# Two transformer layers on one core: masks kept in memory, and lone weight units loaded by one 1 MB transfer in place of two halves

## The chip, the cores and the metric

The kernel runs on one core of one Trainium2 chip. A core has TensorE (PE in the rows; PEld is its loading of weights), VectorE (DVE), ScalarE (ACT), GpSimd (POOL) and SyncE (SP). Here SP issues nearly all the transfers, ACT and POOL a few. The metric is the time of one execution in microseconds (us) on the device; less is better. Three runs were timed and one more was profiled.

## The reference, cut to what matters

One inference step of a decoder of two layers, for a prompt of 256 tokens and 8 sequences of 4 new tokens, T = 288 columns in all. Each layer normalizes x, projects it by one wide matrix, runs three branches on the columns, joins them and adds them back:

```python
h = rmsnorm(x, pre)                        # 2048 wide
z, xbc, dt, q, k, v, ... = split(h @ w_in)
a = ssd_branch(z, xbc, dt, ...)            # 4 groups of 8 heads: conv, scan over 2 chunks, gated norm
b = attention(rope(q), rope(k), v, window=128, sinks)   # 16 query heads, 4 key/value heads, masked
c = short_conv(B, C, h_in)                 # B * conv3(C * h_in)
x = x + rmsnorm(concat(a, b, c) @ w_out, post)
x = x + sigmoid(x @ ple_gate) * (p[i] @ ple_proj)
```

Beside x it returns, for each layer, the new keys and values (the old ones moved on by 4), convolution rows and scan states. All numbers are fp32.

## The kernel before

**Weights.** A weight unit is a block of 2048 by 128 numbers, 1 MB, held as 128 partitions of 16 blocks of 128 columns. A layer has 142: 4 in a preamble (two of keys, K0 and K1, then two of values), 4 groups of 22 (k = 0 to 21), 32 for the output projection, 2 for the per-layer embedding and 16 for its gate. Each unit is two halves of 512 KB, and half h has number 2u or 2u+1. Most units run alone; K0 and K1, the first four units of the output and the first three of the gate run side by side, half against half (`SIDE_BY_SIDE`).

A half passes through three rings of six slots, `RAW`, `WHI` and `WLO`. SP loads it (`load_unit`, L372) into `RAW` as soon as TensorE has used up the half six before it (`halves_used`, which TensorE raises after each half). ACT makes a rounded copy in `WHI` (`split_hi`, L806), DVE the remainder in `WLO` (`split_lo`, L1190), and TensorE computes three products for each of the 16 blocks: hi by hi (L473), lo by hi (L474), hi by lo (L475), into a bank of 288 columns. A unit is 48 such matmuls. Units that run alone alternate between two main banks; TensorE waits until the bank is free again (`bank_free`).

**What sets the order.** Each engine's program is written out by hand, and each runs in order. In iteration k of a group ACT first takes unit k out of its bank where that is its task, then makes two splits, and only then goes on:

```python
def split_after(u):
    split_hi(2 * u + 5)      # second half of unit u+2
    split_hi(2 * u + 6)      # first half of unit u+3
```

DVE does the same with 2u+4 and 2u+5. ACT's later work in an iteration: at k = 5 a convolution step and the exponentials of the attention scores (L989 to L997), at k = 6 and others tanh (L912), at k = 8 the first convolution rows (L964 to L968), tanh and four copies of the turned probabilities (L1006), at k = 13 a convolution and its tanh. DVE takes these on: at k = 6 the denominators (L1366, L1368) and probabilities (L1455), at k = 13 the activated values (L1481). TensorE turns the probabilities (L563), multiplies them by the values (L572 to L574) and, at other places, turns the activated values (L683). ACT's group norm and the new states (L541) stand at a group's change. In the gate part ACT makes three splits (L806) ahead of tanh (L1150); DVE adds (L1623, L1625).

**Preamble.** K0 and K1 run side by side in both main banks, with the step sizes' columns (L514 to L516) beside them. Then the value units use the same two banks, so TensorE waits there until ACT has swapped the halves of K (L815) and DVE has rotated it (`rotate`, L1220 to L1223). ACT copies the values (L853), stores K to `kout` (L874), moves the old cache (`kold`, `vold`, L894, L895) and stores the values (L884, L885).

**SP, group by group.** After the load of unit 1 (unit 2 in group 0), SP waits for the last group's end and for the state's store (`s1_stored`), reads the group's keys back from `kout` (`KCUR`, L408), the cached keys (`KC`, L409) and the masks by ten transfers (`MSK`, L410, L412, L415), and only then goes on loading weights. `MSK` shares memory with other work of the same iteration, and so it is loaded anew in each group. After unit 3 it loads the values (L419 to L422).

## Time and profile before

| | |
|---|---|
| median of 3 runs | 2180.59 us (2180.2 to 2182.91) |
| the profiled execution | 2181.6 us |
| its span, first to last instruction | 2179.8 us |
| TensorE busy | 2062.8 us, 95% of the span |
| DVE busy | 1387.8 us, 64% |
| ACT busy | 1081.5 us, 50% |
| POOL busy | 62.1 us, 3% |
| HBM traffic over the span | 169 GB/s |

An engine that is busy for the whole span sets its length; where one is busy for 95%, what is left are its waits, which a view lists by line and by the instruction that ended them. The chain that ended last is followed back from the last instruction. The granted clock (PEclk) is TensorE's, 1.00 for 2.4 GHz and 0.50 for 1.2 GHz; its mean over the span was 0.979. In a timeline each line is a group of like instructions in a row, with the start of the first and the time until the last one's end, and in brackets how long its engine had been idle and what released it.

### The profile page before, as it was taken

Reading aid. Unit: us, or ns where it says so; the run is one execution under the profiler, and the core shown is the slowest. Engines: PE = TensorE matmul, PEld = TensorE weight load, DVE = VectorE, ACT = ScalarE, POOL = GpSimd, SP = SyncE. Lnnn points to the kernel's source line nnn. Section 1 sums busy time; section 2 is a strip of 40 time slices with the busy share of each in tenths; the row PEclk is TensorE's granted clock in tenths of the full one; section 3 lists DMA queues with packets and bytes.
Section 4 is the critical chain, followed back from the end, with each engine's and each line's share of the span. In section 5 each row is a group of like instructions: output and inputs, shape, how many; then the busy total and the mean of one; then the engine's idle time right before and its main releaser. Section 6 shows DMA issues by size and latency. Waiting matters only on the chain.

```text
span 2179.8 us, 39335 instructions
## 1 busy us (share of the span) xinstructions
PE 2062.8 (95%) x15582; PEld 1993.2 (91%) x15582; DVE 1387.8 (64%) x2339; ACT 1081.5 (50%) x2151; POOL 62.1 (3%) x141
## 2 busy tenths in 40 slices
PE   4899999999989999999968999999999999999999
PEld 4799899899989989999968998998998998999999
DVE  4567676677667774347554677676766777644575
ACT  4556455446455553345444564564554465433543
POOL 0000000001001000000000000000000010000000
PEclk9999999999999999999989999999999999999999
DMA  5654464455365455554536545644644553655544
GB/s 189 185 179 146 144 215 153 159 177 176 115 203 187 130 195 182 178 177 150 165 118 199 181 135 179 195 138 148 214 150 160 178 175 122 210 176 182 168 155 150
DMA packets 121279, 367.25 MB, mean 168 GB/s; under 512 B 31144, under 2 KB 37096, under 8 KB 119656
## 3 DMA queue, kind: packets, MB, share of 16 engines
q1 hardware_dynamic: 108464, 332.73, 47.4%
q10 hardware_dynamic: 12488, 29.65, 3.8%
q8 instruction: 123, 2.02, 0.4%
q0 software_dynamic: 144, 2.36, 0.3%
q14 instruction: 60, 0.49, 0.1%
HBM read 336.75 MB, written 32.01 MB: 169 GB/s over the span
## 4 chain that ended last, share of the span: by engine, by line
PE 85%; DVE 6%; ACT 2%; DMA 2%; SPq 1%; DVEq 1%; issue 1%; ACTq 1%
PE main L473 26%; PE main L475 25%; PE main L474 25%; DMA raw<-wts 2%; DVE wlo L1190 1%; PE yb L592 1%; DVE conv_sum L1428 1%; PE yo L607 1%; PE yo L596 1%; PE t L683 1%; ACTq L824 1%; DVEq L1602 1%; DVE y_or_x L1604 0%; SPq L415 0%; PE a L582 0%
## 5 line engine op out<-in xcount | busy, mean ns | idle before, releaser
L473 PE MATMUL main<-h_hi,whi 128*128 128x288 f32 x3952 | 1194.8, 302 | 65.1 <-DVE work L1220 28.6
L474 PE MATMUL main<-h_lo,whi 128*128 128x288 f32 x3952 | 1178.0, 298 | 0.0
L475 PE MATMUL main<-h_hi,wlo 128*128 128x288 f32 x3952 | 1174.1, 297 | 0.0
L1190 DVE TENSOR_TENSOR wlo<-raw,whi 128x1024 fp32r<-128x1024 f32 x568 | 692.0, 1222 | 450.1 <-ACT whi L806 436.1
L473 PEld LDWEIGHTS main<-h_hi,whi 128*128 128x128 f32 x3952 | 752.8, 190 | 85.6 <-DVE work L1220 32.0
L806 ACT ACTIVATE whi<-raw 128x1024 fp32r<-128x1024 f32 x568 | 576.7, 1053 | 378.9 <-DMA raw<-wts 210.9
L474 PEld LDWEIGHTS main<-h_lo,whi 128*128 128x128 f32 x3952 | 754.1, 191 | 3.2 <-issue 1.9
L475 PEld LDWEIGHTS main<-h_hi,wlo 128*128 128x128 f32 x3952 | 755.3, 191 | 0.0
L1428 DVE SCALAR_TENSOR_TENSOR conv_sum<-conv_in,gpar_sb,conv_sum 128x312 f32<-128x312 f32 x144 | 90.2, 626 | 113.8 <-ACT conv_sum L968 105.8
L475 PE MATMUL main<-yssd_hi,wlo 128*128 128x288 f32 x512 | 151.7, 296 | 0.0
L473 PE MATMUL main<-yssd_hi,whi 128*128 128x288 f32 x512 | 151.5, 296 | 0.0
L474 PE MATMUL main<-yssd_lo,whi 128*128 128x288 f32 x512 | 149.7, 292 | 0.0
L912 ACT ACTIVATE tanh<-main 128x288 f32<-128x288 f32 x64 | 26.3, 410 | 168.8 <-PE main L475 168.7
L474 PEld LDWEIGHTS main<-yssd_lo,whi 128*128 128x128 f32 x512 | 97.4, 190 | 0.1
L473 PEld LDWEIGHTS main<-yssd_hi,whi 128*128 128x128 f32 x512 | 96.2, 188 | 0.1
L475 PEld LDWEIGHTS main<-yssd_hi,wlo 128*128 128x128 f32 x512 | 96.1, 188 | 0.0
L964 ACT ACTIVATE conv_in<-conv_state_in 128x24 f32<-128x24 f32 x48 | 11.0, 228 | 162.5 <-PE main L475 162.5
L1341 DVE SCALAR_TENSOR_TENSOR work<-tanh,main 128x288 f32<-128x288 f32 x64 | 28.9, 452 | 93.4 <-ACT tanh L912 93.4
L1084 ACT ACTIVATE conv_sum<-main 128x288 f32<-128x288 f32 x32 | 13.1, 410 | 117.9 <-PE main L475 117.9
L1692 POOL COPY short_state_out<-conv_in 128x2 f32<-128x2 f32 x16 | 11.4, 711 | 1312.6 <-DVE conv_in L1408 1312.6
L815 ACT ACTIVATE work<-main 32x288 f32<-32x288 f32 x80 | 32.1, 401 | 30.4 <-PE main L475 29.3
L1313 DVE TENSOR_TENSOR work<-work,decay_last 128x512 f32<-128x512 f32 x64 | 43.8, 685 | 1.5
(272 smaller groups left out, 1754.6 us busy)
## 6 DMA issues: line engine op xcount, KB each, us to landing
raw<-wts SPq DMA_DIRECT2D x568, 512.0 KB, 3.7
work<-s_t SPq DMA_DIRECT2D x32, 512.0 KB, 5.3
ssm_s<-work ACTq DMA_DIRECT2D x8, 2048.0 KB, 8.8
y_or_x<-xs SPq DMA_DIRECT2D x16, 288.0 KB, 4.3
xs<-y_or_x ACTq DMA_DIRECT2D x2, 2016.0 KB, 7.6
y_or_x<-x SPq DMA_DIRECT2D x4, 576.0 KB, 6.1
xs<-y_or_x POOLq DMA_DIRECT2D x1, 2304.0 KB, 7.6
work<-kc_t SPq DMA_DIRECT2D x8, 256.0 KB, 4.0
```

Of the source, the lines that this page charges most:

```text
L473: mm(out, w_hi, x_hi_, start=start, stop=False)
L474: mm(out, w_hi, x_lo_, start=False, stop=False)
L475: return mm(out, w_lo, x_hi_, start=False, stop=stop)
L592: last = mm(YB.t[64 * r:64 * r + 64, c * P:c * P + w], XDT[0:w, c, h * HD:(h + 1) * HD], m[0:w, c * P:c * P + w], start=True, stop=True)
L596: mm(YO.t[:, 0:P], S0[:, i * P:(i + 1) * P], XC[:, 1, P:2 * P], start=True, stop=True)
L806: fn(WHI[h % RING][:, :], RAW[h % RING][:, :], ACT.Copy).then_inc(hi_done, 1)
L815: last = fn(dst[a:a + 32, :], src[b:b + 32, 0:T], ACT.Copy)
L912: fn(TH[n % 2][:, 0:w], src, ACT.Tanh, scale=0.5).then_inc(th_ready, 1)
L1190: return tt(dst, raw, hi.bitcast(F32), ALU.subtract)
L1313: tt(stv, stv, DEC[:, :, 1 + b:2 + b].to_broadcast([P, HG, HD]), ALU.mult)
L1341: stt(dst, TH[n % 2][:, 0:T], 1.0, main[:, 0:T], ALU.add, ALU.mult).then_inc(th_used, 1)
L1428: last = stt(s[:, :], f[:, j:j + CW], GP[:, G_CW + 4 * t + j:G_CW + 4 * t + j + 1], s[:, :], ALU.mult, ALU.add)
```

## The change

Units that run alone are loaded by one transfer of 1 MB. The six slots of `RAW` become parts of one tensor, `RAW_ALL`, and the transfer fills two neighbours. SP waits until TensorE has used up the whole unit that lay there; the splits of both halves wait for the whole transfer. Units that run side by side are still loaded by halves. Where ACT and DVE make their splits in the groups, the output and the gate is as before.

The masks have a tensor of their own and are loaded once, by POOL, at the program's start. In the preamble the value units go to the banks `YB` and `YO`; the splits are put ahead of the swaps and rotations; group 0's keys are copied from memory on the core in place of `kout`; the stores to `kout` and `vout` move from ACT to SP, and `kold` and `vold` from ACT to SP at iteration 8 of group 1. Some work buffers share memory in another way; for that, the output part waits for the last state's store at its sixth row in place of the eighth.

```diff
         raw_names = ExitStack()
-        RAW = [raw_names.enter_context(nc.sbuf_tensor(f"raw{i}", [P, HALF], F32)) for i in range(RING)]
+        RAW_ALL = raw_names.enter_context(nc.sbuf_tensor("raw", [P, RING * HALF], F32))
+        RAW = [RAW_ALL[:, i * HALF:(i + 1) * HALF] for i in range(RING)]
...
-        WK_N = 15360
+        MSK = sb("masks_sb", 3 * P + P + NSM)
+        WK_N = 14816
...
-        YB, YO = Bank("yb", 1, 5, 3), Bank("yo", 1, 6, 2)
+        YB, YO = Bank("yb", 2, 5, 3), Bank("yo", 2, 6, 2)
...
+        loads, landed = [0] * RING, []
+        for h in range(2 * NUNITS):
+            if run_of(h // 2)[1] > 1 or h % 2 == 0:
+                loads[h % RING] += 1
+                landed.append((h % RING, 16 * loads[h % RING]))
+            else:
+                landed.append(landed[-1])
         def slot_landed(h):
-            return raw_landed[h % RING], 16 * (h // RING + 1)
+            s, n = landed[h]
+            return raw_landed[s], n
...
         def _(sp):
             def load_unit(u):
+                if run_of(u)[1] == 1:
+                    s = 2 * u % RING * HALF
+                    if 2 * u + 1 >= RING:
+                        sp.wait_ge(halves_used, 2 * u + 1 - RING + 1)
+                    sp.dma_start(RAW_ALL[:, s:s + UNIT], wts[half_source(2 * u)[0]]).then_inc(raw_landed[2 * u % RING], 16)
+                    return
                 for h in (2 * u, 2 * u + 1):
                     if h >= RING:
...
                     for k in range(GRP_U):
                         load_unit(gunit(L, g, k))
-                        if k == (1 if g else 2):
+                        if g == 0 and k == 1:
+                            sp.wait_ge(k_ready, L * 2 + 2)
+                            for i in range(2):
+                                sp.dma_start(kout[L, 2 * i:2 * i + 2].rearrange("h d n -> (h d) n"), KTT[:, i, :]).then_inc(k_stored, 16)
+                        if g == 0 and k == 3:
+                            sp.wait_ge(v_tok, L * 2 + 2)
+                            for i in range(2):
+                                for h in range(2):
+                                    v_h = VT[:, i, :].rearrange("p (c h d) -> p c h d", c=3, h=2)[:, :, h, :]
+                                    sp.dma_start(vout[L, 2 * i + h, 0:NPR].rearrange("(c p) d -> p c d", p=P), v_h[:, 0:2]).then_inc(v_stored, 16)
+                                    sp.dma_start(vout[L, 2 * i + h, NPR:T], v_h[0:NSM, 2]).then_inc(v_stored, 16)
+                        if g == 1 and k == 8:
+                            sp.dma_start(kold[L], kc_t[L].rearrange("g d (b w) -> (g d) b w", w=P)[:, :, NS:P]).then_inc(old_copied, 16)
+                            sp.dma_start(vold[L], vc_t[L][:, NS:P, :]).then_inc(old_copied, 16)
+                        if k == 1:
                             if L + g > 0:
                                 sp.wait_ge(y_sq, it(L, g - 1, 3, 2))
                             sp.wait_ge(s1_stored, L * (G * 16) + g * 16 + 16)
-                            sp.wait_ge(k_stored, L * 32 + 32)
-                            sp.wait_ge(tok_ready, L + 1)
+                            if g > 0:
+                                sp.wait_ge(k_stored, L * 32 + 32)
                             for r in range(2):
-                                sp.dma_start(KCUR[64 * r:64 * r + 64, :], kout[L, g]).then_inc(att_in, 16)
+                                sp.dma_start(KCUR[64 * r:64 * r + 64, :], kout[L, g] if g else KTT[0:64, 0, :]).then_inc(att_in, 16)
                             sp.dma_start(KC[0:64, :], kc_t[L, g]).then_inc(att_in, 16)
-                            sp.dma_start(MSK[:, 0:3 * P], masks[:, 0:3 * P]).then_inc(msk_in, 16)
-                            new = masks[0:NSM, NMASK - NSM:NMASK].unsqueeze(1).to_broadcast([NSM, 4, NSM])
-                            sp.dma_start(MSK[:, 4 * P:4 * P + NSM], new).then_inc(msk_in, 16)
-                            own = masks[0:NS, 3 * P:4 * P].unsqueeze(1).to_broadcast([NS, 4, P])
-                            for b in range(NB):
-                                sp.dma_start(MSK[16 * b:16 * b + 16, 3 * P:4 * P], own).then_inc(msk_in, 16)
-                        if k == 3:
+                        if k == (3 if g else 5):
...
-                for k in (2, 3):
-                    project(unit(L, k), k % 2, fill(L, k % 2, k // 2))
+                for k, bk in ((2, YB), (3, YO)):
+                    wait(bk.free, bk.in_pre(L, 0))
+                    for n in range(KT):
+                        wait_half(unit(L, k), n)
+                        last = product(bk.t[:, 0:T], unit(L, k), n, HHI, HLO, n, n == 0, n == KT - 1)
+                        if n % 8 == 7:
+                            last.then_inc(halves_used, 1)
+                    pe.sem_inc(bk.full, 1)
                 def turn_values(i):
                     bk = (YB, YO)[i]
                     wait(v_ready, L * 2 + (i + 1))
-                    wait(bk.free, bk.in_pre(L, 0))
+                    wait(bk.free, bk.in_pre(L, 1))
...
-                for k in range(PRE_U):
-                    act.wait_ge(halves_used, used(unit(L, k)))
-                    if k < 2:
-                        swap(KSW[:, k, :], MAIN[k % 2]).then_inc(k_swapped, 1)
-                    else:
-                        fn(VTT[:, k - 2, :], MAIN[k % 2][:, 0:T], ACT.Copy).then_inc(v_ready, 1)
-                        act.drain().then_inc(bank_free[k % 2], 1)
-                    split_after(unit(L, k))
+                def keep_values(i):
+                    bk = (YB, YO)[i]
+                    act.wait_ge(halves_used, used(unit(L, 2 + i)))
+                    fn(VTT[:, i, :], bk.t[:, 0:T], ACT.Copy).then_inc(v_ready, 1)
+                    act.drain().then_inc(bk.free, 1)
+                first_half = 2 * unit(L, 0)
+                for h in (5, 6, 7):
+                    split_hi(first_half + h)
+                act.wait_ge(halves_used, used(unit(L, 1)))
+                for k in range(2):
+                    swap(KSW[:, k, :], MAIN[k]).then_inc(k_swapped, 1)
+                for k in range(4):
+                    split_hi(first_half + 8 + k)
                     if k == 0:
...
                         act.wait_ge(dt_u, L + 1)
                         fn(DTC[0:32, :], DTU[0:32, :], ACT.Ln).then_inc(dt_ln, 1)
                     if k == 1:
+                        keep_values(0)
+                    if k == 2:
                         act.wait_ge(ac_ready, L + 1)
                         fn(AC3[0:32, :], AC0[0:32, :], ACT.Copy).then_inc(ac_hi, 1)
...
-                    if k == 2:
-                        for i in range(2):
-                            act.wait_ge(k_ready, L * 2 + (i + 1))
-                            act.dma_start(kout[L, 2 * i:2 * i + 2].rearrange("h d n -> (h d) n"), KTT[:, i, :]).then_inc(k_stored, 16)
+                    if k == 3:
+                        keep_values(1)
+                        split_hi(first_half + 12)
                 def store_values(i):
                     bk = (YB, YO)[i]
-                    act.wait_ge(bk.full, bk.in_pre(L, 0))
+                    act.wait_ge(bk.full, bk.in_pre(L, 1))
                     fn(VT[:, i, 0:2 * P], bk.t[:, 0:2 * P], ACT.Copy)
                     fn(VT[0:NSM, i, 2 * P:3 * P], bk.t[0:NSM, 2 * P:3 * P], ACT.Copy).then_inc(v_tok, 1)
-                    act.wait_ge(v_tok, L * 2 + (i + 1))
-                    for h in range(2):
-                        v_h = VT[:, i, :].rearrange("p (c h d) -> p c h d", c=3, h=2)[:, :, h, :]
-                        act.dma_start(vout[L, 2 * i + h, 0:NPR].rearrange("(c p) d -> p c d", p=P), v_h[:, 0:2]).then_inc(v_stored, 16)
-                        act.dma_start(vout[L, 2 * i + h, NPR:T], v_h[0:NSM, 2]).then_inc(v_stored, 16)
                     act.drain().then_inc(bk.free, 1)
                 def keep_steps():
...
                     act.drain().then_inc(T0.free, 1)
-                act.dma_start(kold[L], kc_t[L].rearrange("g d (b w) -> (g d) b w", w=P)[:, :, NS:P]).then_inc(old_copied, 16)
-                act.dma_start(vold[L], vc_t[L][:, NS:P, :]).then_inc(old_copied, 16)
...
-                    if i == 7:
+                    if i == 5:
...
-                for k in range(PRE_U):
-                    split_after(unit(L, k))
-                    if k < 2:
-                        dve.wait_ge(k_swapped, L * 2 + (k + 1))
-                        rotate(KTT[:, k, :], KSW[:, k, :], MAIN[k], k).then_inc(k_ready, 1)
-                    if k == 0:
-                        step_sizes()
+                first_half = 2 * unit(L, 0)
+                for h in (4, 5, 6, 7):
+                    split_lo(first_half + h)
+                for k in range(2):
+                    dve.wait_ge(k_swapped, L * 2 + (k + 1))
+                    rotate(KTT[:, k, :], KSW[:, k, :], MAIN[k], k).then_inc(k_ready, 1)
+                step_sizes()
+                for k in range(4):
+                    split_lo(first_half + 8 + k)
...
-                                dve.wait_ge(msk_in, it(L, g, 10, 9) * 16)
+                                dve.wait_ge(msk_in, 160)
...
             pool.dma_start(xs[0], YX[:, 0:KT * T]).then_inc(x_slab0, 16)
+            pool.dma_start(MSK[:, 0:3 * P], masks[:, 0:3 * P]).then_inc(msk_in, 16)
+            new = masks[0:NSM, NMASK - NSM:NMASK].unsqueeze(1).to_broadcast([NSM, 4, NSM])
+            pool.dma_start(MSK[:, 4 * P:4 * P + NSM], new).then_inc(msk_in, 16)
+            own = masks[0:NS, 3 * P:4 * P].unsqueeze(1).to_broadcast([NS, 4, P])
+            for b in range(NB):
+                pool.dma_start(MSK[16 * b:16 * b + 16, 3 * P:4 * P], own).then_inc(msk_in, 16)
```

On SP, at the change from group 0 to group 1 of the first layer (`raw<-wts` is a load of weights, `work<-kout` and `work<-kc_t` the keys, `work<-masks` the masks), before:

```order
L372 DMA raw<-wts 128x1024 [waits halves_used] x20
L408 DMA work<-kout 64x288 [waits k_stored,tok_ready,s1_stored,y_sq]
L408 DMA work<-kout 64x288
L409 DMA work<-kc_t 64x1024
L410 DMA work<-masks 128x384
L412 DMA work<-masks 128x1x32
L415 DMA work<-masks 16x1x128 x8
L372 DMA raw<-wts 128x1024 [waits halves_used] x4
L419 DMA work<-vc_t 128x512 [waits v_stored]
```

and now:

```order
L383 DMA raw<-wts 128x2048 [waits halves_used] x10
L439 DMA work<-kout 64x288 [waits k_stored,s1_stored,y_sq]
L439 DMA work<-kout 64x288
L440 DMA work<-kc_t 64x1024
L383 DMA raw<-wts 128x2048 [waits halves_used] x2
L444 DMA work<-vc_t 128x512 [waits v_stored]
```

The masks' ten transfers are gone between the keys and the next weights, and four loads of halves have become two of units.

On ACT, in the first layer's preamble (`whi<-raw` is a split, `work<-main 32x288` one of the four moves by which a key unit's halves are swapped), before:

```order
L847 ACTIVATE dt_params<-dt_params 32x1 [waits layer_in]
L815 ACTIVATE work<-main 32x288 [waits halves_used]
L815 ACTIVATE work<-main 32x288 x3
L806 ACTIVATE whi<-raw 128x1024 [waits raw_landed5]
L806 ACTIVATE whi<-raw 128x1024 [waits raw_landed0,halves_used]
L859 ACTIVATE work<-work 32x288 [waits dt_abs]
L861 ACT_TABLE_LOAD
L861 ACTIVATE work<-work 32x288 [waits dt_u]
L815 ACTIVATE work<-main 32x288 [waits halves_used]
L815 ACTIVATE work<-main 32x288 x3
L806 ACTIVATE whi<-raw 128x1024 [waits raw_landed1,halves_used]
L806 ACTIVATE whi<-raw 128x1024 [waits raw_landed2,halves_used]
```

and now:

```order
L878 ACTIVATE dt_params<-dt_params 32x1 [waits layer_in]
L837 ACTIVATE whi<-raw 128x1024 [waits raw_landed4]
L837 ACTIVATE whi<-raw 128x1024 [waits raw_landed0,halves_used] x2
L846 ACTIVATE work<-main 32x288 [waits halves_used]
L846 ACTIVATE work<-main 32x288 x7
L837 ACTIVATE whi<-raw 128x1024 [waits raw_landed2,halves_used]
L896 ACTIVATE work<-work 32x288 [waits dt_abs]
L898 ACT_TABLE_LOAD
L898 ACTIVATE work<-work 32x288 [waits dt_u]
L837 ACTIVATE whi<-raw 128x1024 [waits raw_landed2,halves_used]
```

Three splits now stand ahead of both swaps, one behind the other, the eight moves of both key units follow in one go, and only then the step sizes' exponential (L896) and the next splits.

On ACT, in group 1 at iterations 4 and 5, up to the first exponential (L995 before, L1026 now), before:

```order
L806 ACTIVATE whi<-raw 128x1024 [waits raw_landed5,halves_used]
L806 ACTIVATE whi<-raw 128x1024 [waits raw_landed0,halves_used]
L806 ACTIVATE whi<-raw 128x1024 [waits raw_landed1,halves_used]
L806 ACTIVATE whi<-raw 128x1024 [waits raw_landed2,halves_used]
L989 ACTIVATE conv_sum<-conv_in,gpar_sb 128x304 [waits u_ready]
L995 ACTIVATE work<-work 128x128 [waits att_max]
```

and now:

```order
L837 ACTIVATE whi<-raw 128x1024 [waits raw_landed4,halves_used]
L837 ACTIVATE whi<-raw 128x1024 [waits raw_landed0,halves_used] x2
L837 ACTIVATE whi<-raw 128x1024 [waits raw_landed2,halves_used]
L1020 ACTIVATE conv_sum<-conv_in,gpar_sb 128x304 [waits u_ready]
L1026 ACTIVATE work<-work 128x128 [waits att_max]
```

The splits stand in the same places, but now the second split of iteration 4 and the first of iteration 5 wait for the same transfer (slot 0's), and the second of iteration 5 for the next one (slot 2's), which brings a whole unit.

## Rows read from the trace of the kernel before

**Rows 1.** The page: busy time by engine, and the chain that ended last, by engine.

```profile
PE 2062.8 (95%) x15582; PEld 1993.2 (91%) x15582; DVE 1387.8 (64%) x2339; ACT 1081.5 (50%) x2151; POOL 62.1 (3%) x141
...
PE 85%; DVE 6%; ACT 2%; DMA 2%; SPq 1%; DVEq 1%; issue 1%; ACTq 1%
```

**Rows 2.** TensorE's waits over the whole span: us in total, times, longest.

```profile
PE main L473 <- DVE work L1220: 28.6, 10, 4.0
...
PE t L541 <- DVE rs_v L1211: 13.2, 6, 2.8
...
PE main L473 <- DVE wlo L1190: 2.5, 3, 1.6
```

**Rows 3.** TensorE's waits, 0 to 100 us (layer 0), then 1115 to 1200 us (layer 1).

```profile
PE main L473 <- DVE work L1220: 5.5, 2, 4.0
...
PE a L556 <- DVE work L1223: 5.5, 1, 5.5
...
PE a L556 <- DVE work L1223: 5.8, 1, 5.8
...
PE main L473 <- DVE work L1220: 4.3, 2, 4.0
```

**Rows 4.** Stretches: from:to, length, busy of PE PEld DVE ACT POOL, PEclk, DMA share, GB/s.

```profile
57.40:60.80 3.40, 3.40 (x17) 3.40 (x16) 2.08 (x7) 2.27 (x4) 0.00 (x0) 0.50 0.00 0
...
66.30:70.00 3.70, 3.70 (x28) 3.70 (x29) 1.57 (x4) 2.43 (x4) 0.00 (x0) 1.00 0.40 130
...
98.40:105.20 6.80, 5.46 (x24) 4.81 (x25) 5.16 (x7) 4.21 (x5) 0.00 (x0) 0.50 0.81 297
...
1177.00:1183.80 6.80, 3.72 (x17) 3.07 (x18) 4.30 (x6) 4.39 (x8) 0.00 (x0) 0.50 0.89 245
...
262.30:269.00 6.70, 3.72 (x13) 3.22 (x14) 6.17 (x13) 6.57 (x11) 0.00 (x0) 0.50 0.40 132
```

**Rows 5.** Loads of weights: KB each, us to landing; the page, then issues at 1012.9.

```profile
raw<-wts SPq DMA_DIRECT2D x568, 512.0 KB, 3.7
...
raw<-wts SPq DMA_DIRECT2D x2, 512.0 KB, 5.1
```

**Rows 6.** Timeline, ACT, DVE and PE around iteration 5 of group 1: start, length, instruction.

```profile
296.24 2.01 ACT L806 ACTIVATE whi<-raw 128x1024 fp32r<-128x1024 f32 x2 [4.59 <-PE main L475]
...
302.64 0.41 ACT L912 ACTIVATE tanh<-main 128x288 f32<-128x288 f32 x1 [0.33 <-PE main L475]
...
305.87 1.93 DVE L1455 TENSOR_SCALAR work<-work 128x128 f32<-128x128 f32 x8
...
308.85 0.82 PE L563 MATMUL t<-cst,work 128*128 128x128 f32 x6
```

**Rows 7.** Timeline, ACT and PE around iteration 8 of group 1.

```profile
317.98 1.99 ACT L806 ACTIVATE whi<-raw 128x1024 fp32r<-128x1024 f32 x2
...
321.50 1.10 ACT L1006 ACTIVATE work<-a 128x384 f32<-128x384 f32 x2
...
323.27 0.43 PE L572 MATMUL t<-work 128*64 128x128 f32 x2
```

**Rows 8.** Timeline, ACT and DVE around iteration 13 of group 1.

```profile
358.23 0.47 ACT L912 ACTIVATE tanh<-conv_sum 128x312 f32<-128x312 f32 x1 [1.43 <-DVE conv_sum L1428]
...
359.26 0.41 DVE L1481 SCALAR_TENSOR_TENSOR work<-tanh,conv_sum 128x256 f32<-128x256 f32 x1
```

**Rows 9.** Timeline, ACT and PE at the first gate unit of layer 0.

```profile
1007.63 2.94 ACT L806 ACTIVATE whi<-raw 128x1024 fp32r<-128x1024 f32 x3
...
1013.01 0.41 ACT L1150 ACTIVATE tanh<-main 128x288 f32<-128x288 f32 x1 [2.44 <-PE a L475]
...
1014.01 0.40 PE L473 MATMUL main<-h_hi,whi 128*128 128x288 f32 x1 [1.04 <-DVEq L1624]
```

**Rows 10.** Timeline of SP's DMA issues at the change to group 1.

```profile
247.36 5.45 SPq L415 DMA_DIRECT2D work<-masks  x8
```

**Rows 11.** Timeline of ACT at the change of layers.

```profile
1100.99 1.06 ACT L806 ACTIVATE whi<-raw 128x1024 fp32r<-128x1024 f32 x1 [0.20 <-DMA raw<-wts]
```

More of the change, by code:

```diff
@@ L212, in hybrid_step @@
         XSQ = cut(KT * T, 0)
-        DT0 = cut(T, HEAVY + 2400)
+        RST = cut(T, HEAVY)
+        HF = [cut(T) if i else cut(T, KT * T + DTW) for i in range(6)]
+        DT0 = cut(T, PR_AT)
         AC0 = cut(T)
@@ L219, in hybrid_step @@
         DTC = cut(T)
-        RST = cut(T)
-        HF = [cut(T) for _ in range(6)]
         assert at[0] <= LATE
@@ L232, in hybrid_step @@
         DTRAW = post.enter_context(nc.sbuf_tensor("dt_raw", [P, DTW], F32))
-        assert 3 * KT * T + DTW <= WK_N and LATE >= 2 * KT * T + 7 * T and 2 * KT * T + UNIT - KT * T <= HEAVY + 2400
+        assert 3 * KT * T + DTW <= WK_N and LATE >= 2 * KT * T + 5 * T and 2 * KT * T + UNIT - KT * T  <= WK_N
         PRAW = YX[:, KT * T:KT * T + 2 * T]
@@ L611, in _ @@
                     for k in range(GRP_U):
-                        project(gunit(L, g, k), k % 2, fill(L, k % 2, (PRE_U + g * GRP_U + k) // 2))
+                        project(gunit(L, g, k), k % 2, fill(L, k % 2, 1 + (g * GRP_U + k) // 2))
                         if k < 2 and g > 0:
```

10 lines of the change are left out of this document (5 added, 5 removed).

## The prediction, made before the changed kernel ran

> **What bounds the kernel now.** I read the busy shares first, then the chain of waits, then TensorE's own waits. TensorE is busy for 2062.8 of 2179.8 us, and the chain that ended last lies on TensorE for 85% [rows 1]. So a change counts only where it moves one of TensorE's waits, or the clock after one. The table of TensorE's waits shows which there are: 28.6 us in ten waits on the rotation of K or the queries (L1220), 13.2 us in six on the group norm (L541), and for a late split of weights only 2.5 us in three [rows 2]. The reader is to see from this that the loads don't bound the kernel.
>
> A wait has a second price. The granted clock stood at 0.50, the 1.2 GHz level, in these stretches: 3.4 us after the 4.33 us idle at 52.3, 6.8 us around the wait for the first query at 94.0 to 99.7, 6.8 us after each of the two in the second layer's start (the last of them is shown), 6.7 us at a group's change [rows 4]. It stayed at 1.00 behind an idle of 1.79 us that ended at 66.3 [rows 4]. A stretch at half clock gives back half its length in full-clock work. Between 1.8 and 4.2 us of idle these rows show nothing.
>
> **Resident masks and preamble.** In each layer's start TensorE now waits for the first bank while ACT swaps and DVE rotates K: at most 4.0 us, 5.5 us with the second K in layer 0 and 4.3 us in layer 1; then 5.5 and 5.8 us for the first query [rows 3]. With the two V units in other banks, and with the rotations, splits and KCUR no longer behind the DMA chain through kout and the masks, I follow each new chain and find no wait of that size: V's 13 us cover swaps and rotations. Gain: 4.2+1.7+0.7+5.6 = 12.2 us of idle in layer 0 (with about 0.2 us of turnover left at each place) and 10.6 us in layer 1. The clock adds half of 3.4 and 6.8 us = 5.1 in layer 0 and half of 6.8 twice = 6.8 in layer 1 [rows 4]. Sum: 17.3 + 17.4 = **-34.7 us**. A bound: if a wait of 3 us stays in each layer, 6 us less; nothing more can be had, as the waits listed are taken whole.
>
> The masks' ten DMAs are issued once, from POOL, which is idle then. Their removal from SP takes them out of every group change; the eight small ones alone are 5.45 us of issue [rows 10]. Yet the load behind them wasn't late because of them alone: it needs the whole unit before it used, which the last group's end allows only at about the same time, and the state's store on ACT now comes after a later split. I work out +0.5 us at each of six changes, **+3 us**; the ends are -9.3 us each (both waits there, 2.3 + 3.77 us and the 6.7 us at half clock [rows 4]) and +2. I stay near zero as the wait on L541 hangs on the split of the third unit, which lands no earlier. kout, vout, kold and vold move to SP; an issue there costs about 0.6 us like the row for the masks' (5.45 us for eight) [rows 10], and SP has room. Their data delays a load by some 2 us, hidden, since splits stand a whole unit (6.4 us) ahead of TensorE. Aliased memory and the earlier wait for the state's store (i==5): nothing, the stores are long done.
>
> **One transfer of 1 MB.** A lone half lands 3.7 us after its issue; two issued back to back 5.1 us in the median, beside other loads [rows 5]. A whole unit released at one moment therefore lands in about 5.0 us (an estimate from these rows; ends 4.4, the middle of 3.7 and 5.1, and 5.5). A second matter is when it may start: SP waited for one half slot, now it waits for the whole unit. That is half a unit later, 3.2 us, for the first half; the second half starts as before.
>
> Who sees it? Not TensorE directly: lo of a half is needed a unit later. But ACT does. In iteration k, after the evacuation, it splits the second half of unit k+2 and then the first half of unit k+3, and only then goes on. The first half of k+3 was released in the middle of unit k and had landed when ACT came to it: at 296.24 both splits ran in one go, 2.01 us [rows 6]. After the change it is released when unit k ends (T, the moment at which ACT starts) and lands at T+5.0, so the split ends at T+6.1 in place of T+2.0. All that stands behind it on ACT starts 4 us later, in every iteration, of which one lasts 6.4 us (296.24 to 302.64) [rows 6]. ACT has room for the sum; what matters are chains through ACT's later work that TensorE takes up soon.
>
> (b) Iteration 5: behind the splits (which end at 298.25) stand an activation and the exponentials, which fill ACT until shortly before the next unit's tanh, 302.64, on which DVE's denominators and probabilities hang (305.87 + 1.93 = 307.8); TensorE takes them at 308.85 to 309.0 [rows 6]. With the split's end at 302.3, 4.1 us later, less the 0.3 us for which tanh now waits for TensorE, tanh starts 3.8 us later. Margin 309.0 - 307.8 = 1.2. TensorE waits 2.6 us. Eight groups: **+20.8**.
>
> (c) Iteration 8: the split (317.98 to 319.97) ends at 322.65 at the earliest (T 316.6 + 6.1), 2.7 us later; behind it tanh and the four copies of the turned probabilities, which end at 322.60, for values that start at 323.27 [rows 7]. Margin 0.7: 2.0 us x 8 = **+16.0**.
>
> (d) Iteration 13: tanh at 358.23 waits for DVE now [rows 8]. The split now ends at 359.5, so tanh comes 1.3 us later; the DVE step behind it stood at 359.26, waiting for a split of its own, so 0.8 us arrive. x8 = **+6.4**. The smaller wait before the last iteration of a group (0.2 x 6) gives **+1.2**.
>
> (e) Gate: ACT split three halves at 1007.63 and was free for tanh at 1013.01; TensorE restarted at 1014.01 [rows 9]. The third of these halves is now released only with its whole unit at 1012.6, lands at 1017.6, is split by 1018.7; tanh, add and the lo split follow, and TensorE restarts at about 1020.5: 6.5 us x 2 layers = **+13.0**, and such an idle (over 4.2 us) drops the clock as in [rows 4], half of 6.8 us x 2 = **+6.8**.
>
> (f) In the PLE part one split of 1.0 to 1.3 us stands ahead of a copy that TensorE waits for: 1.3 x 2 = **+2.6**. At the layer's change a split that waited until 1100.99 [rows 11] ends 1.6 us later: **+1.6**.
>
> Sum: 20.8+16.0+6.4+1.2+3+13.0+6.8+2.6+1.6 = +71.4. The waits of (b) and (c) are 2.0 and 2.6 us; the nearest row without a lost clock is 1.79, the nearest with one 4.33 [rows 4]. I take none, being nearer to the former; the other end is 16 x 3.4 = +54 us.
>
> Together +71.4 - 34.7 = +36.7 us on the profiled execution's 2181.6 us, 2218.3; this execution is 1 us above the median of 2180.59, so **2217 us**. A landing at 4.4 in place of 5.0 us takes 0.6 x 24 = 14 us off (b) to (d), one at 5.5 adds 12.
>
> For the landing there is a page of the Trainium skill: DMA: Bandwidth & Descriptors, section Anatomy of one DMA, gives about 2.0 us + bytes/436 GB/s. For 512 KB that is an estimate of 3.2 us, where the row shows 3.7 [rows 5]; for 1 MB it gives 4.4 us, and the sum would be 2203 us.
>
> **Rivals.**
> R1, faster: the late split stays hidden. It is so if 1 MB lands within about 2.5 us less than I say, or if the margins of (b) to (d) are larger in most groups than in the one I read. The rows for landing speak against it (3.7 us for half the data [rows 5]). Then only the preamble's gain is left: 2180.6 - 34.7 = 2146 us; with the whole of the group changes' end, -9.3 x 6, 2090 us. Chance 0.16.
> The Trainium skill has a rule in this direction, on the page DMA: Bandwidth & Descriptors, section Bandwidth: batch transfers to 1 MiB or more for at least 75% of peak. By it the loads would take less of the DMA engines; what that could bring here is bounded by TensorE's waits for wlo, 2.5 us [rows 2], so 2144 us with R1 and 2214 us with the forecast.
> R2, slower still: each wait of (b) and (c) drops the clock, 2217 + 54 = 2271 us. For it: the stretches in [rows 4] begin soon after any idle above 4.2 us; against it: these are half as long. Chance 0.13.
> R3, about the same: the stalls of (b) and (c) are real but a stall in one shortens the next (a wait at (b) gives ACT time), so half of 36.8 us is lost, and (e) loses its clock term. 2217 - 18.4 - 6.8 = 2192 us; with a landing at 4.4 us also, 2178. Chance 0.14, of which 0.05 within 0.2% and 0.02 below.
> R4, the change's own claim fails in the preamble: the first wait only moves to the V units' banks. +34.7, so 2252 us. Chance 0.05, slower.
>
> **How the numbers follow.** Forecast 0.52 (2203 to 2229, slower by its own terms), R1 0.16, R2 0.13, R3 0.14, R4 0.05. Faster by over 0.2%: 0.16 + 0.02 = 0.18; within 0.2%, which is about what a measurement of this kernel can tell from no change: 0.05; slower: 0.77. The range leaves out R1 (0.16) and holds R3's lower end and R2: 2178 to 2272.
>
> **What would show it.** Right: at iterations 6 to 7 and 8 to 9 TensorE idles of 2 to 3 us before the turned probabilities (L563 of before) and the values (L572), in all eight groups; ACT's idle ahead of its split is put down to the load of weights in nearly every iteration; at the gate a gap of 6 to 8 us; no idle over 1 us at the places of [rows 3]. Wrong: if the median landing of the 1 MB load is far from 5 us, the terms (b) to (e) fall or rise with it; if TensorE has no wait at (b) and (c), R1 holds; if the clock reads 0.50 after those waits, R2.

## The result, and the profile after

The changed kernel takes 2223.89 us in the median of four runs (2221.31 to 2229.87), the kernel before, measured again beside it, 2181.59 us. The ratio is 1.0198, with a 95% interval from 1.0175 to 1.0221: slower by 42 us, where 37 us had been forecast, and inside the range.

These are lines of the page of the changed kernel: busy times, the chain by engine, ACT's group of splits, and the 1 MB loads of weights (KB each, us to landing).

```profile
PE 2073.6 (93%) x15582; PEld 1998.9 (90%) x15582; DVE 1391.4 (63%) x2339; ACT 1086.1 (49%) x2151; POOL 81.3 (4%) x151
...
PE 67%; DMA 13%; DVE 8%; ACT 5%; DVEq 3%; issue 2%; ACTq 1%; SPq 1%
...
L837 ACT ACTIVATE whi<-raw 128x1024 fp32r<-128x1024 f32 x568 | 594.3, 1055 | 859.5 <-DMA raw<-wts 814.5
...
raw<-wts SPq DMA_DIRECT2D x266, 1024.0 KB, 4.8
```

TensorE's share of the chain fell from 85% [rows 1] to 67%, and 13% now lies on transfers, nearly all of them weights. ACT's splits sat 814.5 us in idle time that a load of weights ended; in the page of before that was 210.9 us. The 1 MB load lands after 4.8 us in the median (forecast 5.0).

TensorE's waits in the changed kernel (total us, times, longest) answer to [rows 2] and [rows 3]:

```profile
PE t L594 <- DVE work L1488: 19.2, 8, 2.7
PE t L714 <- DVE work L1519: 16.6, 8, 2.2
...
PE main L498 <- DVE work L1251: 14.5, 6, 3.3
PE main L498 <- DVEq L1657: 13.9, 2, 7.0
...
PE t L603 <- ACT work L1037: 10.2, 8, 1.3
...
PE t L678 <- ACTq L1038: 3.0, 6, 0.8
PE a L613 <- ACT decay_last L955: 3.0, 8, 1.0
...
PE a L587 <- DVE work L1254: 1.0, 2, 0.5
...
PE t L572 <- DVE rs_v L1242: 0.3, 1, 0.3
```

Three waits stand there in all eight groups: two new ones ahead of the turned probabilities (L594) and the values (L603, with L678 ahead of it in six), and one ahead of the turned activated values (L714) that was 2.3 us in all before. The gate's wait (L1657) is 7 us twice. What was there before is gone or smaller: L572, the former L541, fell from 13.2 to 0.3 us, the wait on the rotation from 28.6 to 14.5 us (only the six group changes are left), L587, the former L556, to 1.0 us.

Since both kernels run the same 15582 matmuls in the same stages, the start of the n-th matmul in one trace can be set against that in the other, and the growth of the difference tells where time went. In us:

| stage | forecast | from the two traces |
|---|---|---|
| two preambles | -34.7 | -32.7 |
| six group changes | +3 | -24 |
| inside the eight groups | +44.4 | +77.6 |
| two gates | +19.8 | +15.6 |
| embedding | +2.6 | +3.2 |
| change of layers | +1.6 | 0.0 |
| sum | +36.7 | +39.7 (2179.8 to 2219.5 of span) |

The two large misses, -27 and +33 us, cancel, which is luck: a right total stood on a sum with two wrong terms, and the runs below look for their causes.

How the waits inside a group come about is read in the timelines of the changed kernel in group 1, iteration 5 (ACT, then DVE, then PE):

```profile
284.04 1.06 ACT L837 ACTIVATE whi<-raw 128x1024 fp32r<-128x1024 f32 x1 [1.35 <-PE main L500]
289.07 1.06 ACT L837 ACTIVATE whi<-raw 128x1024 fp32r<-128x1024 f32 x1 [3.97 <-DMA raw<-wts]
...
294.09 0.39 ACT L943 ACTIVATE tanh<-main 128x288 f32<-128x288 f32 x1
...
297.30 1.93 DVE L1488 TENSOR_SCALAR work<-work 128x128 f32<-128x128 f32 x8
...
299.28 1.11 PE L594 MATMUL t<-cst,work 128*128 128x128 f32 x4 [2.48 <-DVE work L1488]
```

ACT did the first split at 284.04, when it had the unit, and then sat 3.97 us until the next whole unit had landed. The second split began at 289.07, five us behind the first; in [rows 6] both ran in one go from 296.24. So the exponentials and tanh came late (294.09), and with them DVE's probabilities, which end at 299.2, and TensorE waited 2.48 us. In [rows 6] the probabilities were ready 1 us before TensorE asked.

### The profile page after: what moved, and what is told of

The parts are those of the page before. It is cut to its first block, busy times and chain, and to the rows that moved or that the text cites. A ratio compares the mean times of both kernels' runs of the same rounds, so it can differ in the third digit from the quotient of the medians.

```text
span 2219.5 us, 38995 instructions
## 1 busy us (share of the span) xinstructions
PE 2073.6 (93%) x15582; PEld 1998.9 (90%) x15582; DVE 1391.4 (63%) x2339; ACT 1086.1 (49%) x2151; POOL 81.3 (4%) x151
## 4 chain that ended last, share of the span: by engine, by line
PE 67%; DMA 13%; DVE 8%; ACT 5%; DVEq 3%; issue 2%; ACTq 1%; SPq 1%
PE main L498 20%; PE main L500 19%; PE main L499 19%; DMA raw<-wts 12%; DVE wlo L1221 2%; ACT whi L837 1%; DVE conv_sum L1461 1%; PE yb L623 1%; ACT work L1026 1%; ACT work L1037 1%; DMA ssm_p<-work 1%; PE t L714 1%; ACTq L855 1%; DVEq L1635 1%; PE yo L627 0%
## 5 line engine op out<-in xcount | busy, mean ns | idle before, releaser
L498 PE MATMUL main<-h_hi,whi 128*128 128x288 f32 x3888 | 1174.9, 302 | 64.0 <-DVE h_lo L1221 15.7
L499 PE MATMUL main<-h_lo,whi 128*128 128x288 f32 x3888 | 1158.5, 298 | 0.0
L500 PE MATMUL main<-h_hi,wlo 128*128 128x288 f32 x3888 | 1154.8, 297 | 0.0
L837 ACT ACTIVATE whi<-raw 128x1024 fp32r<-128x1024 f32 x568 | 594.3, 1055 | 859.5 <-DMA raw<-wts 814.5
L498 PEld LDWEIGHTS main<-h_hi,whi 128*128 128x128 f32 x3888 | 740.9, 191 | 83.1 <-issue 28.4
L499 PEld LDWEIGHTS main<-h_lo,whi 128*128 128x128 f32 x3888 | 741.9, 191 | 3.2 <-issue 1.9
L500 PEld LDWEIGHTS main<-h_hi,wlo 128*128 128x128 f32 x3888 | 742.9, 191 | 0.0
L1731 POOL COPY short_state_out<-conv_in 128x2 f32<-128x2 f32 x16 | 16.7, 1045 | 1289.2 <-DVE conv_in L1441 1289.2
L1514 DVE SCALAR_TENSOR_TENSOR work<-tanh,conv_sum 128x256 f32<-128x256 f32 x48 | 20.3, 423 | 50.2 <-ACT tanh L943 50.1
L995 ACT ACTIVATE conv_in<-conv_state_in 128x24 f32<-128x24 f32 x48 | 10.9, 227 | 80.0 <-PE main L500 78.1
L1719 POOL COPY conv_state_out<-conv_in 128x3 f32<-128x3 f32 x48 | 29.0, 603 | 470.5 <-ACT conv_sum L999 285.9
```

The costliest lines, as they stand in the source:

```text
L498: mm(out, w_hi, x_hi_, start=start, stop=False)
L499: mm(out, w_hi, x_lo_, start=False, stop=False)
L500: return mm(out, w_lo, x_hi_, start=False, stop=stop)
L837: fn(WHI[h % RING][:, :], RAW[h % RING][:, :], ACT.Copy).then_inc(hi_done, 1)
L1719: nc.gpsimd.tensor_copy(CSO[:, t * 27:t * 27 + 3], f[:, NPR:NPR + 3])
```

## The experiments

The theory: the 1 MB load releases and lands half a unit's work later, ACT runs in order and is held at its second split, and what stands behind it is late for TensorE; the masks' removal is what gained at the group changes. The main rivals: the stores that moved onto SP's queue cost the time; the larger transfer as such does; the masks have no part in it. The ratios and intervals are against the kernel before, measured again beside each run.

**Halves again, everything else as changed (e1).**

```diff
-            if run_of(h // 2)[1] > 1 or h % 2 == 0:
+            if True:
...
-                if run_of(u)[1] == 1:
+                if False:
```

> The changed kernel with all weight units loaded by two halves of 512 KB again; masks, preamble and stores stay as changed. Theory (the 1 MB load holds up ACT's second split, and that is the whole loss): the ledger of the two traces, stage by stage, gives -32.7 us in the two preambles and -25.4 us at the six group changes, and +78 us inside the groups and +19 us at gate and embedding; the last two vanish, so about 2181.6 - 58 = 2123 us, with no waits on L594, L603 and above 0.3 us on L714. Rival (part of the 78 us comes from the stores and copies that were moved onto SP's queue, in front of weights): the waits inside the groups stay at least in part, 2150 to 2200 us. Rival 2 (the gain at the group changes comes from the later split order, not from the masks): no more than -33 us, about 2148 us.

Measured: 2111.74 us, ratio 0.9686 (0.967 to 0.9702). Its busy line and waits:

```profile
PE 2036.8 (97%) x15582; PEld 1971.5 (93%) x15582; DVE 1387.5 (66%) x2339; ACT 1082.1 (51%) x2151; POOL 66.0 (3%) x151
...
PE main L498 <- DVEq L1450: 4.9, 2, 2.6
PE t L603 <- ACT work L1037: 2.6, 2, 1.3
PE t L714 <- DVE work L1519: 2.4, 8, 0.3
...
PE main L498 <- DVE work L1251: 0.3, 1, 0.3
```

The three waits inside the groups are gone but for L603 in group 1 of each layer; L714 is back at 0.3 us each. So the 1 MB load alone costs 112 us in this kernel, and the rest of the change gains 69 us over the kernel before. Matmul by matmul against the kernel before: preambles -33, group changes about -7 to -8 each, and +3.9 and +4.3 in group 1 of each layer, where L1450 and L603 wait. The forecast for this run was 11 us too slow: with halves the group changes lose their waits wholly (0.3 us on L1251), with 1 MB they keep 14.5 us.

TensorE's busy time is 2036.8 us at a mean granted clock of 0.995, against 2073.6 us at 0.980 with 1 MB. So of the 110 us between the two spans 37 are matmuls at the lower clock, and 73 are idle.

**1 MB loads alone, in the kernel before (e2).** The edit is the change's `RAW_ALL`, `loads`, `slot_landed` and `load_unit`, and nothing else of it.

> The kernel before with the 1 MB loads alone; masks, preamble and stores as before. Theory: +78 us inside the groups, +19 us at gate and embedding, nothing gained in the preamble, so 2278 us, and somewhat more or less where the group change and the preamble meet late splits (2265 to 2300 us). Rival (the loss comes from the moved stores and copies): under 2220 us. Rival 2 (bigger transfers help and something else costs): 2182 us or less.

Measured: 2306.28 us, ratio 1.0579 (1.0563 to 1.0595).

```profile
PE t L557 <- DVE rs_v L1227: 30.6, 6, 5.5
...
PE t L579 <- DVE work L1471: 19.1, 8, 2.6
...
PE main L489 <- DVE wlo L1206: 12.3, 3, 5.9
```

The waits inside the groups are the same as in the changed kernel (L579 19.1 us, as L594 there), without any moved store. That strikes the rival with the stores. It came out 28 us above the forecast, for two costs that the forecast didn't hold. Matmul by matmul against the kernel before, 12 us stand in the two preambles, where the waits for a late split of weights rose from 2.5 to 12.3 us, and 18 us at the six group changes, where the group norm's wait rose from 13.2 to 30.6 us. Without the masks the 1 MB loads cost 21 us at the group changes (the changed kernel over e1), so there the two costs come close to adding up.

**The second split behind ACT's other work, 1 MB kept (e3).**

```diff
-                        split_after(gunit(L, g, k))
+                        split_hi(2 * gunit(L, g, k) + 5)
+                        if not 2 <= k < 14:
+                            split_hi(2 * gunit(L, g, k) + 6)
...
+                        if 2 <= k < 14:
+                            split_hi(2 * gunit(L, g, k) + 6)
                         if k == 20:
```

> The changed kernel, 1 MB loads kept, but in iterations 2 to 13 of each group ACT makes its second split (the one that waits for the whole next unit) behind the iteration's other work and not ahead of it. Theory (ACT, in order, is held by that split, and its later work is late): the waits on L594 (19.2 us), L603 and L678 (13.2 us) and 14 of the 16.6 us on L714 vanish, and with them the lost clock, so 2224 - 65 to 78 = 2146 to 2159 us. Rival (the loads themselves come too late for TensorE, or share the DMA engines badly): the waits move to the weights' splits (lo of L1221), 2200 us or more.

Measured: 2171.51 us, ratio 0.9956 (0.9941 to 0.9971).

```profile
PE main L498 <- DVEq L1454: 9.8, 2, 5.2
...
PE t L714 <- DVE work L1523: 2.4, 8, 0.3
```

Nothing was done to the loads, and the waits on L594, L603 and L678 are gone, L714 is back at 2.4 us. So TensorE was late because ACT was held up, not because weights were missing: that is the theory's main claim. Matmul by matmul, 51 of the 69 us that the 1 MB loads cost inside the groups are back. The time is 13 us above the forecast's upper end, mostly for a reason that the forecast didn't hold: L1454, two waits of up to 5.2 us in group 1, grew from 1.8 to 9.8 us, beside the old cache's copies (e7; in e9, with the copies in pieces, this wait isn't in the list).

**Masks loaded in every group by SP again (e4).** The ten transfers move from POOL's start to SP behind `KC`, and DVE waits for each group's own.

> The changed kernel with the masks loaded again in every group by SP's ten transfers ahead of the weights (into their own tensor), everything else as changed. Theory (the group changes gained because the masks no longer stand between the keys and the weights): the six group changes lose what they gained, 25 us, and the wait on L572 comes back with 2 to 3 us each; 2245 to 2255 us. Rival (as forecast, the load is bound by the unit before it and the gain has another cause): 2224 us, no wait on L572.

Measured: 2267.6 us, ratio 1.0397 (1.0381 to 1.0412).

```profile
PE t L578 <- DVE rs_v L1248: 30.4, 6, 5.6
...
PE main L504 <- DVE work L1257: 18.0, 6, 3.2
```

44 us more than the changed kernel and above the theory's 2245 to 2255. Nearly all of it stands at the group changes (42 of the 48 us by which the profiled spans differ): the group norm waits 30.4 us in place of 0.3. The prediction had put the masks' part near zero.

**Two halves, both issued at the whole unit's release (e5).**

```diff
-                    sp.dma_start(RAW_ALL[:, s:s + UNIT], wts[half_source(2 * u)[0]]).then_inc(raw_landed[2 * u % RING], 16)
+                    n = half_source(2 * u)[0]
+                    for c in range(2):
+                        sp.dma_start(RAW[(2 * u + c) % RING][:, :], wts[n][:, c * HALF:(c + 1) * HALF]).then_inc(raw_landed[(2 * u + c) % RING], 16)
```

> The changed kernel, but a lone unit is loaded by two transfers of 512 KB that are both issued when the whole unit before it is used up (the moment at which the 1 MB transfer starts), each half with its own landing. It tells the later release from the larger transfer. The 1 MB load landed after 4.8 us in the median, a lone half after 3.7: the first half, which ACT's second split needs, lands about 1.1 us earlier. Theory (ACT's second split is the path, and both the later release and the transfer's length count, the release more): the waits on L594, L603/L678 and L714 lose about 1.1 us each time, 8 x 3.3 = 26 us of 46, and some of the lost clock, so 2224 - 26 to 36 = 2188 to 2198 us. Rival (the larger transfer itself is the cost): near the kernel with halves, 2112 to 2135 us. Rival (two transfers gain nothing, they land together): 2224 us.

Measured: 2162.53 us, ratio 0.9931 (0.991 to 0.9951).

```profile
PE t L596 <- DVE work L1490: 11.5, 8, 1.7
PE t L716 <- DVE work L1521: 8.6, 8, 1.2
PE t L605 <- ACT work L1039: 8.3, 7, 1.3
...
PE main L500 <- DVE work L1253: 6.5, 6, 1.5
...
raw<-wts SPq DMA_DIRECT2D x568, 512.0 KB, 4.6
```

So the 112 us part into 51 for the later release (e5 over e1; the first half of a unit landed 3.9 us after its issue in the median and the second 4.8) and 61 for waiting on the whole MB in place of its first half. The idle waits at the three places fell from 46 to 28 us, less than the 26 us expected, yet the time fell by 61 and not by 26 to 36 us. Most of the difference is the clock: the mean granted clock is 0.991 in place of 0.980 and TensorE's busy time 2047.5 us in place of 2073.6. The forecast of this run, like the first one, left that term too small, and it held nothing for the group changes, where the wait fell from 14.5 to 6.5 us.

**The gate by halves (e6).** `load_unit` and `landed` take the halves' way for the gate's units.

> The changed kernel, with the gate's 13 lone units loaded by halves again and all others by 1 MB. Theory (the gap of 7 us at the gate comes from the third early split, whose half is released with its whole unit): the wait on L1657 falls from 13.9 to about 2.1 us and the step of +15.6 us of the two gates vanishes: 2208 us. Rival (it comes from elsewhere): 2224 us.

Measured: 2209.05 us, ratio 1.013 (1.0113 to 1.0146), 15 us less than the changed kernel.

```profile
PE main L498 <- DVEq L1657: 2.1, 2, 1.0
```

The wait is that of before. The timeline of ACT in the changed kernel shows it, and answers to [rows 9]:

```profile
1019.36 2.00 ACT L837 ACTIVATE whi<-raw 128x1024 fp32r<-128x1024 f32 x2
1028.91 1.06 ACT L837 ACTIVATE whi<-raw 128x1024 fp32r<-128x1024 f32 x1 [7.55 <-DMA raw<-wts]
1029.87 0.39 ACT L1181 ACTIVATE tanh<-main 128x288 f32<-128x288 f32 x1
```

Two splits went through, the third sat 7.55 us for its whole unit, and tanh came behind it, at 1029.87.

**The old cache's copies in four pieces (e7).** From e1:

```diff
-                        if g == 1 and k == 8:
-                            sp.dma_start(kold[L], kc_t[L].rearrange("g d (b w) -> (g d) b w", w=P)[:, :, NS:P]).then_inc(old_copied, 16)
-                            sp.dma_start(vold[L], vc_t[L][:, NS:P, :]).then_inc(old_copied, 16)
+                        if k == 8:
+                            sp.dma_start(kold[L][g * HD:(g + 1) * HD], kc_t[L, g].rearrange("d (b w) -> d b w", w=P)[:, :, NS:P]).then_inc(old_copied, 16)
+                            sp.dma_start(vold[L][g], vc_t[L, g][NS:P, :]).then_inc(old_copied, 16)
```

> The kernel with halves and the other changes, but the old cache's two copies (0.97 MB each), which stood in SP's queue at iteration 8 of group 1, are cut into four pieces and spread over iteration 8 of all four groups. Theory (the two copies ahead of the weights hold up ACT for 12 us and TensorE for 3.9 and 4.3 us in the two layers): these 8 us vanish, the waits on L498 for L1450 (4.9 us) and on L603 (2.6 us) too: 2112 - 8 = 2104 us. Rival (each piece still holds up the weights by its share, and all eight meet a short margin): the same 2112 us or a few us more.

Measured: 2103.73 us, ratio 0.9649 (0.9635 to 0.9664). In e1 the split behind the copies stood so:

```profile
292.01 1.06 ACT L837 ACTIVATE whi<-raw 128x1024 fp32r<-128x1024 f32 x1 [12.15 <-DMA raw<-wts]
```

With the pieces the waits on L1450 and L603 are no longer in the list. This is the fastest version found, 76 us below the kernel before and 120 below the changed one.

**Halves, and masks per group on SP (e8).** It is e1 with the edit of e4.

> The kernel with halves and the changed preamble and stores, but the masks loaded again in every group by SP, ahead of the weights. It parts the masks' share from the preamble's. Theory (the masks on SP are worth the whole step at the six group changes, 7 to 8.4 us each, and the preamble the rest): 2112 + 47 = 2159 us, and the waits on L572 (13 us) and L1251 (23 us) come back at the group changes. Rival (the changed preamble and stores brought part of the group changes' gain, by a shorter queue on ACT and SP): 2130 to 2145 us.

Measured: 2160.05 us, ratio 0.9902 (0.9886 to 0.9919).

```profile
PE main L504 <- DVE work L1257: 19.3, 6, 3.3
...
PE t L578 <- DVE rs_v L1248: 14.0, 6, 3.2
```

Preamble and stores alone are worth 20 us here (32 in the preambles, less what the copies in group 1 and, by 2 us, the group changes take back), and resident masks 48 us.

**1 MB loads with all that in their way removed (e9).** It joins e3, e6 and the pieces of e7.

> 1 MB loads with what the runs showed to be in their way taken off: the second split behind the other work in iterations 2 to 13, the gate's units by halves, the old cache's copies in four pieces over the groups. It asks whether 1 MB loads can be made as good as halves. Theory (what is left of their cost stands at the group changes, about 4 us each, since the split ahead of the group norm still waits for a whole unit): 2171.5 - 15 (gate) - 10 to 12 (copies) = about 2145 us, above the 2104 us of halves with the same pieces. Rival (ACT's order was all): 2104 to 2115 us.

Measured: 2139.92 us, ratio 0.9814 (0.9799 to 0.9829), 36 us above e7.

```profile
PE main L498 <- DVE work L1255: 15.3, 6, 3.3
```

Most of what is left stands at the group changes (25 of the 39 us by which the profiled spans differ): a split of a whole unit still comes ahead of the group norm there, and ACT sat 6.28 us for it at the change to group 1. That this order is the cause there wasn't tried.

## Why the prediction was right, and where it was not

**What bounds it, and the preamble: right.** -32.7 for -34.7 us. The waits of [rows 3] have gone and so have the stretches at half clock behind them.

**One transfer of 1 MB: mechanism right.** ACT's second split ends 6.1 us after ACT took the unit (284.04 to 290.13) in place of 2.0 [rows 6], the 4 us that the prediction had worked out, and the work behind it is late; e3 shows that this order is the path. The landing was 4.8 us for an estimate of 5.0. The fit of the Trainium skill (DMA: Bandwidth & Descriptors, Anatomy of one DMA), which the page gives for transfers that GpSimd issues, makes an estimate of 4.4 us of 1 MB; the loads here are SP's, and the trace lies between the two, nearer to the estimate from rows. The rule of the Trainium skill in the section Bandwidth of that page, to batch to 1 MiB or more, is about the share of peak bandwidth. The loads don't bound this kernel, and e1 against the changed kernel puts such loads at +112 us. The Trainium skill's page Perfetto Trace Analysis, section DMA Optimizations, says that splitting transfers into smaller chunks may let some of them start sooner. That is what the halves do here: e5 puts the earlier release at 51 us.

**(b) and (c): right in size.** 19.2 us measured for 20.8; 10.2 + 3.0 = 13.2 for 16.0.

**(d): mis-sized, 14.3 us for 6.4** (16.6 less the 2.3 us of before). The step took each iteration as starting on time and priced its own split alone. Neither held, as group 1 shows (from ACT, DVE, ACT and PE):

```profile
346.69 1.06 ACT L837 ACTIVATE whi<-raw 128x1024 fp32r<-128x1024 f32 x1 [2.76 <-DMA raw<-wts]
...
348.13 0.43 DVE L1514 SCALAR_TENSOR_TENSOR work<-tanh,conv_sum 128x256 f32<-128x256 f32 x1 [0.82 <-ACT tanh L943]
...
354.60 0.46 ACT L943 ACTIVATE tanh<-conv_sum 128x312 f32<-128x312 f32 x1 [0.51 <-DVE conv_sum L1461]
...
356.60 0.94 PE L714 MATMUL t<-cst,work 128*128 128x128 f32 x4 [2.18 <-DVE work L1519]
```

In iteration 12 the second split came at 346.69 and tanh behind it, and DVE waited 0.82 us for that tanh. So DVE's next split and iteration 13's convolution were late, and ACT's tanh of iteration 13 waited 0.51 us for this convolution: its own split, which had ended at 354.09, was not what came last. In all eight groups this tanh waits for the convolution, and in seven DVE had waited for the tanh of iteration 12. DVE's step on the activated values now starts 7.6 us after TensorE has ended the unit (355.62 for 348.02), where it was 5.7. A stall in an in-order engine carries over, here into the next iteration and by way of another engine.

**The clock behind (b) to (d): mis-sized.** I took none, with 54 us as the other end, as I saw no row between 1.8 and 4.2 us of idle. There was one: the stretch at half clock at a group's change, from 262.3 on [rows 4], begins with a wait of 1.94 us, and the next wait came only at 263.1:

```profile
262.28 0.79 PE L541 MATMUL t<-x,b_masked 96*128 96x512 f32 x1 [1.94 <-DVE rs_v L1211]
```

By the same count the idles that I gave as 4.33 and 1.79 us are 4.03 and 1.49; I had counted from the start of the last matmul. In the changed kernel the granted clock was below 1.00 in ten of the 24 stretches of four microseconds behind the waits of (b) to (d), here one at full clock and two below (columns as in [rows 4]):

```profile
122.60:126.60 4.00, 3.97 (x32) 3.98 (x33) 3.65 (x7) 1.06 (x1) 0.00 (x0) 1.00 0.80 326
177.90:181.90 4.00, 4.00 (x23) 4.00 (x24) 3.83 (x5) 1.12 (x2) 0.00 (x0) 0.68 0.55 229
299.30:303.30 4.00, 4.00 (x22) 4.00 (x23) 0.90 (x2) 0.00 (x0) 0.00 (x0) 0.64 0.72 303
```

TensorE had idled 2.34 (full clock), 2.09 and 2.48 us ahead of these stretches. Of the 16 waits of (b) and (d), the 13 from 1.98 to 2.35 us went either way, six of them with a lower clock, and the three from 2.48 to 2.73 us all had one; the tenth stretch follows two shorter waits of (c), 0.82 and 1.29 us, close together. Inside the groups the waits are 51.5 us (19.2, 13.2, 14.3, and 3.0 and 1.8 on L613 and L1450); the other 26 us of the 77.6 are matmuls at the lower clock, by which TensorE's busy time grew by 24 us there, and short pauses. R2 was thus neither wrong nor right: the clock fell behind four waits of (b), one of (c) and five of (d), which R2 didn't hold, and it cost less than half of the 54 us.

**The group changes: wrong, -24 us for +3.** The step that failed is "it needs the whole unit before it used, which the last group's end allows only at about the same time". At the change to group 1 these are ACT's tanh of iteration 20, its issue of the state's store and SP's issues, in the changed kernel and then in the one before, and last the landing of that store before and after:

```profile
231.44 0.41 ACT L943 ACTIVATE tanh<-main 128x288 f32<-128x288 f32 x1 [1.64 <-PE main L500]
...
236.44 0.34 ACTq L1086 DMA_DIRECT2D ssm_p<-work  x1
...
238.51 1.12 SPq L439 DMA_DIRECT2D work<-kout  x2
...
240.32 5.45 SPq L383 DMA_DIRECT2D raw<-wts  x2
...
239.57 0.41 ACT L912 ACTIVATE tanh<-main 128x288 f32<-128x288 f32 x1 [5.55 <-PE main L475]
...
240.11 0.35 ACTq L1055 DMA_DIRECT2D ssm_p<-work  x1
...
252.85 2.35 SPq L372 DMA_DIRECT2D raw<-wts  x4
...
ssm_p<-work ACTq DMA_DIRECT2D x8, 256.0 KB, 4.1
...
ssm_p<-work ACTq DMA_DIRECT2D x8, 256.0 KB, 2.0
```

ACT took unit 20, which TensorE had just ended, at 231.44, and the weights behind the keys were issued at 240.32, 8.9 us later. Before, these were 239.57 and 252.85: 13.3 us. The unit that the load replaces was free in both cases: TensorE had ended it 2.1 us ahead of the issue now (238.27) and 6.5 us ahead of it before (246.39). What held the load before was SP's queue, that is the masks, whose removal I had counted at nothing. e4 and e8 settle the masks' part: 44 us with 1 MB loads, 48 with halves, near the far end of -56 that the prediction had kept. The loads' part at these places was too small in the prediction as well: matmul by matmul the 1 MB loads cost 21 us at the six changes (the changed kernel over e1), so -24 is -45 without them (e1) and +21 for them.

The state's store, for which SP waits ahead of the keys, does come behind a later split, as the prediction said: it was issued 5.0 us after tanh's start in place of 0.5. But it landed after 2.0 us in place of 4.1. That goes with the weight loads and not with the masks: its median is 4.1 us in the kernel before and in every run that loads the groups' units by halves as room comes free (e1, e7, e8), and 2.0 to 2.3 us in every run that waits for a whole unit's room there (e2 to e6, e9). Why it does stays open.

**The gate and the embedding: right** in mechanism, 15.6 and 3.2 us for 19.8 and 2.6. The change of layers cost nothing.

**The old cache's copies: wrong.** "Their data delays a load by some 2 us, hidden" was, with halves, ACT waiting 12 us in group 1 (e1) and TensorE 8 us in the two layers (e7). In e1 the four loads of halves that SP issued behind the two copies of 992 KB landed 16.1, 14.7, 12.7 and 10.8 us after their issue, where the median of all is 3.7. In the changed kernel the two waits on L1450 are only 1.8 us in all, so little of this miss is in its total.

**R1** fell: 2146 us was not reached because ACT's wait was not hidden. Its price was too modest, too: with halves the same edits gave 2112 us. **R3** fell: each of the three waits stands in all eight groups, and (b) and (c) kept 32.4 of their 36.8 us. **R4** fell with the preamble.

## What to carry to other kernels

A larger transfer saved nothing here, where the loads aren't the bound, and in a ring of three units it doubles the step by which room is released and data is usable: ask which in-order engine waits for the first part of it, and what stands behind that wait. When transfers that can be loaded once stand in the queue ahead of weights, price them at the queue's next load, not at their own landing. A stall of two to three microseconds on the matmul engine can cost its clock as well, so a sum of idle times is a lower bound.

## What the runs showed of the hardware

The granted clock is the term that surprised. Behind 16 waits of 1.98 to 2.73 us it fell nine times and held seven times, in one and the same execution, and in the kernel before it stood at 0.50 behind one of 1.94 us. With the waits at the three places cut to at most 1.7 us (e5), and those at the group changes from 3.3 to at most 1.5, the mean granted clock rose from 0.980 to 0.991, and TensorE's busy time fell by 26 us. Over the variants it ran from 0.964 (e2) to 0.995 (e1).
